# A decoder trunk: weight tiles of the GLU, gate and read-out projections loaded at other places of the GpSimd program

### Which function is being tuned?

```python
h = rms_norm(x, pre_mix_g)
proj = h @ w_in          # GLU value | GLU gate | r | k | v | small ranks | gate A | gate B
# A: conformer branch
u = u_val * sigmoid(u_gate)
c = silu(layer_norm(causal_depthwise_conv(u, conv_w) + conv_b))
o_a = c @ w_conv_out
# B: RWKV-7 branch; r, k, v, decay, a, g from the token-shifted columns of proj
def step(s, inp):
    r_t, w_t, k_t, v_t, kk_t, a_t = inp
    sk = einsum('bhvk,bhk->bhv', s, kk_t)
    s = s * w_t[:, :, None, :] - sk[..., None] * (kk_t * a_t)[:, :, None, :] + v_t[..., None] * k_t[:, :, None, :]
    return s, einsum('bhvk,bhk->bhv', s, r_t)
o_b = ((group_norm(y) + bonus) * g) @ w_rwkv_out        # the read-out
m = (sigmoid(gA) * o_a + sigmoid(gB) * o_b) @ w_out
x = x + rms_norm(m, post_mix_g)
x = x + rms_norm(square(relu(rms_norm(x, pre_ffn_g) @ w_ff_up)) @ w_ff_down, post_ffn_g)
```

### What does the change do?

Three loads of wide ring tiles (GLU tiles 0 and 1 and gate-B tile 0 in passes 1 to 3, gate-B 0 and 1 and GLU 0 in pass 0) are issued in blocks 4, 5 and 6 of the elementwise stage and no longer in blocks 5, 6 and 7, and ahead of the block's last GpSimd product instead of behind it. In passes 1 to 3 the two read-out tiles are issued at dense units 19 and 21 of the recurrence and no longer in the group norm (at its blocks 3 and 5); the first gate-A tile goes from its block 7 to its block 3.

```diff
@@ elem(p), GpSimd @@
                 G.tensor_tensor(out=QR[:, kc, 0:8, 64:128], in0=c64(Rx[s][:, 0:512]), in1=E[s][:, :, 1:65], op=ALU.mult).then_inc(*done("pool.R", p, kc))
+                if kc in (4, 5, 6):
+                    stage, i = (WIDE_FIRST if p == 0 else WIDE_LATER)[kc - 4]
+                    load(stage, p, i)
                 if kc < KC - 1:
                     q.wait_ge(*on("act.lo", p, kc, 1, len(segs(p)) - 1))
                     q.wait_ge(*on("dve.el:Q", p, kc))
                     G.tensor_tensor(out=kn[s][:, 0:n], in0=kn[s][:, 0:n], in1=wa[:, kc, 0:n], op=ALU.mult).then_inc(*done("pool.ba", p, kc))
-                if kc >= 5:
-                    stage, i = (WIDE_FIRST if p == 0 else WIDE_LATER)[kc - 5]
-                    load(stage, p, i)
                 if kc % 2 == 0 and kc + 4 < KC:
                     for k in range(3):
                         load("proj", p, ((kc + 4) // 2) * 3 + k)
@@ wkv(p), GpSimd @@
-            behind = {4: [("glu", 1)]} if p == 0 else {8: [("glu", 2), ("glu", 3)], 12: [("gateb", 1)]}
+            behind = {4: [("glu", 1)]} if p == 0 else {8: [("glu", 2), ("glu", 3)], 12: [("gateb", 1)], 19: [("ro", 0)], 21: [("ro", 1)]}
@@ rwkv(p), GpSimd, the loop over the group norm's blocks @@
                 if p > 0 and 2 <= kc < 7:
                     taps(p, kc + 1)
-                if p > 0 and kc in (3, 5, 7):
-                    load(*{3: ("ro", p, 0), 5: ("ro", p, 1), 7: ("gatea", p, 0)}[kc])
+                if p > 0 and kc == 3:
+                    load("gatea", p, 0)
```

### What does the profiler show before the change?

How to read it: one execution, slowest core, us unless ns; L and a number is a source line. 1 busy time by engine, 2 the same in 40 slices (tenths; PEclk the granted TensorE clock), 3 DMA queues, 4 the chain that set the end, 5 groups by cost and what they waited for, 6 DMA issues and landing times.

```text
span 2100.4 us, 55171 instructions; the slowest of 8 cores (2066.7 to 2100.4 us)
## 1 busy us (share of the span) xinstructions
PE 1741.0 (83%) x21892; PEld 973.5 (46%) x21892; DVE 969.5 (46%) x1538; ACT 997.0 (47%) x2032; POOL 439.0 (21%) x552
## 2 busy tenths in 40 slices
PE   3867767598799977789799977788799977789798
PEld 1436654254354435644444445543454445644443
DVE  2585514523431675435441674434440674445432
ACT  4755533543432844554442854544342844554421
POOL 4231132114100321121300321121300321122300
PEclk9888989699899989999999999999999998999999
DMA  7350145888585642177797632177797532177695
GB/s 142 45 86 4 24 102 119 157 191 138 123 156 90 141 76 43 24 144 154 147 172 132 147 63 43 24 140 147 135 187 138 142 70 43 24 146 156 118 164 119
DMA packets 89711, 231.91 MB, mean 110 GB/s; under 512 B 40115, under 2 KB 54451, under 8 KB 74069
## 3 DMA queue, kind: packets, MB, share of 16 engines
q0 software_dynamic: 33840, 171.39, 47.5%
q1 hardware_dynamic: 55621, 57.00, 9.4%
HBM read 375.07 MB, written 15.27 MB: 186 GB/s over the span
## 4 chain that ended last, share of the span: by engine, by line
PE 63%; issue 9%; DVE 9%; ACT 8%; DMA 7%; POOL 2%; SPq 0%; DVEq 0%; ACTq 0%; POOLq 0%
PE psall L491 20%; PE psall L917 11%; PE psall L888 9%; PE psall L833 3%; DMA wball<-w_wide 3%; PE psall L607 2%; DMA SH<-taps 2%; PE psall L587 2%; PE psall L558 2%; PE psall L858 1%; PE psall L877 1%; PE psall L571 1%; POOL SH L1741 1%; DVE SH L1428 1%; DMA SH<-SH 1%
## 5 line engine op out<-in xcount | busy, mean ns | idle before, releaser
L491 PE MATMUL psall<-hT,wball 128*128 128x512 bf16 (+2 forms) x2320 | 473.3, 359 | 35.8 <-DMA wball<-w_wide 19.3
L491 PEld LDWEIGHTS psall<-hT,wball 128*128 128x128 bf16 x2320 | 201.3, 101 | 265.9 <-issue 83.7
L917 PE MATMUL psall<-SH 128*128 128x512 bf16 (+1 forms) x1088 | 237.5, 379 | 0.0
L1466 DVE TENSOR_TENSOR SH<-psall,SH 128x512 bf16<-128x512 f32 x161 | 106.7, 687 | 193.1 <-ACT SH L1076 174.8
L888 PE MATMUL psall<-SH 128*128 128x512 bf16 (+1 forms) x1088 | 192.5, 338 | 1.0 <-ACT SH L1277 1.0
L917 PEld LDWEIGHTS psall<-SH 128*128 128x128 bf16 (+1 forms) x1088 | 106.0, 99 | 130.1 <-issue 5.9
L888 PEld LDWEIGHTS psall<-SH 128*128 128x128 bf16 x1088 | 89.7, 99 | 98.5 <-issue 4.5
L1079 ACT CAST SH<-psall 128x512 bf16<-128x512 f32 x161 | 95.6, 604 | 77.1 <-PE psall L587 77.0
L833 PE MATMUL psall<-SH 128*64 128x512 bf16 x1024 | 123.0, 394 | 10.3 <-DMA SH<-taps 10.1
L587 PE MATMUL psall<-SH 64*64 64x64 bf16 x4128 | 100.0, 198 | 28.5 <-issue 16.6
L1359 DVE SCALAR_TENSOR_TENSOR SH<-psall,pneg,SH 128x512 bf16<-128x512 f32 (+1 forms) x104 | 77.2, 742 | 94.1 <-ACT SH L965 79.4
(11 more groups left out here) (257 smaller groups left out, 3182.7 us busy)
## 6 DMA issues: line engine op xcount, KB each, us to landing
SH<-w_wide POOLq DMA_DIRECT2D x64, 1024.0 KB, 13.1
wball<-w_wide POOLq DMA_DIRECT2D x56, 1024.0 KB, 10.0
wball<-w_narrow POOLq DMA_DIRECT2D x52, 512.0 KB, 11.0
SH<-taps POOLq DMA_DIRECT2D x32, 512.0 KB, 9.0
xu<-x_p SPq DMA_DIRECT2D x22, 512.0 KB, 6.8
SH<-xu SPq DMA_DIRECT2D x64, 135.5 KB, 8.6
gain<-gains SPq DMA_DIRECT2D x16, 512.0 KB, 6.6
y_p<-SH SPq DMA_DIRECT2D x16, 512.0 KB, 2.7
```

The source lines that it names most:

```text
L491: m = P.matmul(psb[bs[si]][:, 0:c1 - c0], lhsT=w[:, k, oc * 128:(oc + 1) * 128], rhs=rhs[:, k, c0:c1], start=(k == 0), stop=(k == nk - 1))
L917: m = P.matmul(psb[ks[b]][0:r, :], lhsT=aT[:, fg * 8 + f, b * 128:b * 128 + r], rhs=w[:, f, :], start=(fg == 0 and f == 0), stop=(fg == 3 ...
L1466: V.tensor_tensor(out=zof(ci, lev), in0=zz, in1=zof(ci, lev - 1), op=ALU.add).then_inc(*done("dve.ZZ", p, ci, lev))
```

### How fast was the old version?

| | before |
|---|---|
| median of 3 runs | 2107.46 us (2099.99 to 2111.7) |
| profiled execution, its own time | 2101.76 us |
| its span (slowest core; cores 2066.7 to 2100.4) | 2100.4 us |
| TensorE busy | 1741.0 us (83%) |
| VectorE / ScalarE / GpSimd busy | 46% / 47% / 21% |
| chain that ended last | TensorE 63%, issue 9%, VectorE 9%, ScalarE 8%, DMA 7%, GpSimd 2% |
| of it: load of wide ring tiles / of taps | 3% / 2% |
| GpSimd's queue, share of the 16 DMA engines' span | 47.5% |

### What happened to the run time?

The kernel now needs 1.0% less time.

| | before | after |
|---|---|---|
| median, 4 runs each | 2103.97 us (2099.99 to 2111.7) | 2082.53 us (2082.11 to 2084.82) |
| ratio | | 0.9896, 95% interval 0.9862 to 0.9929 |
| cores of the profiled execution | 2066.7 to 2100.4 us | 2053.7 to 2080.8 us |
| TensorE busy | 1741.0 us | 1705.2 us, records missing |

The account below looks back on a forecast made before the run. The prediction had TensorE set the pace around the change. About 17 us from the earlier GLU tiles and 4 us from the convolution's taps made 21 us, so 2086 us, range 2073 to 2099.

Parts of the forecast that it names:

- that term: Start of the recurrence, passes 1 to 3: GLU tiles 0 and 1 land before use, 5 to 6.5 us per pass, say 17.
- the sum: Whole kernel: 17 us at the recurrence's start plus 4 us of the convolution's wait for taps, 21 us gained, 2086 us.
- The step that missed: Convolution: of 10.1 us waiting for taps, the wait on taps 5 stays, the one on taps 7 goes, 4 us gained.
- the slower case of the prediction: Convolution's start: read-out loads beside the copies delay it 9.7 us per pass, less 6 gained: 2118 us; chance 0.05.

### Why was the prediction right: the landing of two GLU tiles set the start of the recurrence?

**Main cause.** In passes 1 to 3 TensorE stood at the start of the recurrence until GLU tiles 0 and 1 had landed, 19.3 us in all on the slowest core of the kernel before; with these loads issued a block earlier that wait is gone. With the GLU and gate-B loads moved alone the kernel took 0.9912 of the time before (0.9892 to 0.9931), 18.6 us less. With no load moved, but the first four dense units reading weights that were already in SBUF, it took 0.9913 (0.9896 to 0.9931). So it is the wait for the tiles, and not the order of GpSimd's work, that makes nearly the whole gain.

**The size of that term.** The prediction took 5 to 6.5 us per pass, 17 in all, from when TensorE and VectorE would be done in pass 2: the 6.5 from VectorE's last operand for the scores, the 5 from the two GLU products behind it. In pass 2 the 15.5 us from the last head sum (TensorE's last matmul of the elementwise stage) to the first scores (the recurrence's first matmuls behind the four dense units) became 8.7 us, 6.8 us less. The scores do not wait for the products: after the change they started at 1225.05, 0.25 us behind the operand's end (1224.80), and the products at 1225.38. And VectorE was faster too: its product at the head of each of the last two blocks took 1.64 and 1.65 us before and 1.06 and 1.05 us after, as the last section tells. With the first four units on resident weights and VectorE as slow as before it was 9.3 us, so VectorE's part is 0.6 us. Over three passes and the mean of the cores, head sum to scores fell by 21.6 us. Of that 3.4 us came back inside the recurrence, between the first scores and the last state update, which the sum did not have. It came back (3.4 to 5.7 us) in each of the four kernels without the wait, and not (0.1 us) where the read-out and gate-A loads moved alone. So that 17 was as near to the 18.6 measured is in part luck.

**The clock.** A part of that gain is not idle time. The 16 matmuls behind the wait took 5.69 us, and the granted clock of that stretch was 0.67, of the stretch after it 1.00; without the wait the units run at 1.00 (views by stretch: TensorE, weight loads, VectorE, ScalarE and GpSimd busy, granted clock, DMA share, GB/s; first of the kernel before, then of the one after):

```profile
1228.00:1234.00 6.00, 5.44 (x16) 1.82 (x14) 3.89 (x6) 2.35 (x3) 0.04 (x1) 0.67 0.94 175
1234.00:1238.00 4.00, 3.50 (x16) 1.48 (x16) 0.69 (x1) 0.13 (x1) 0.00 (x0) 1.00 1.06 221
```
```profile
1217.00:1222.00 5.00, 4.90 (x22) 2.06 (x21) 3.77 (x6) 3.48 (x6) 3.48 (x5) 1.00 1.01 211
```

The 2.1 us between 5.69 and the undisturbed 3.61 us per 16 matmuls were in the prediction, which counted them with the wait.

**The step that missed.** The prediction kept the wait on the taps of block 5 (the gate-A tile would take the read-out tile's place ahead of them) and let the one on block 7's go, 4 us gained. On the slowest core every wait on taps of passes 1 to 3 went, block 5's too; over the eight cores these waits fell from 8.0 to 0.9 us, and the convolution became 9.6 us shorter. In pass 2 the gate-A tile was issued 4.3 us ahead of the taps of block 5 (1390.82, 1395.16), the read-out tile only 2.4 us (1399.91, 1402.36), and those taps landed in 8.6 us instead of 12.1.

But a cost that the sum did not have came in: the copies of the convolution's input landed 14.1 us after issue instead of 9.8 in pass 2, beside the two read-out tiles, and the stretch from the last state update to the convolution became 4.9 us longer over the three passes. In passes 1 and 3 that is the convolution's wait for the copies, 2.5 us in the mean of the cores and none before. In pass 2 no core waited for a copy; there TensorE stood longer ahead of the recurrence's last dense units (3.2 us instead of 1.4), as the last section tells. That leaves 4.7 us of the 9.6, near the 4 forecast by two errors that partly cancelled. With the read-out and gate-A loads moved alone the kernel took 0.9988 of the time (0.9974 to 1.0002), 2.5 us less. The late copies were the slower case of the prediction, right in kind and too large in size: it gave them a whole landing per pass, 9.7 us, and the stretch grew by 1.6 us per pass.

The Trainium skill, page "DMA: Bandwidth & Descriptors", section "Issuing engines are not separate DMA queues", has it that DMAs issued by different engines run on the same 16 DMA engines and interleave. The trace agrees: GpSimd's two tiles and SyncE's copies are on two queues, and the copies went from 9.8 to 14.1 us.

**What confirms it.** With the read-out tiles issued behind the last taps the copies landed in 9.3 us, the stretch ahead of the convolution was as short as before the change (19.2 us, 19.1), and the kernel took 0.9842 of the time before (0.9822 to 0.9861), where the change took 0.9896. The sum of the prediction (21 us) was close to the measured 21.4 us with 17 forecast for 18.6 measured and 4 for 2.5; each of the two terms had too small a gain and left out a cost.

**Left open.** Why the recurrence between the first scores and the last state update is 3.4 us longer without the wait ahead of it, these traces do not show. Pass 0 was 4.8 us longer in the mean of the cores, but that need not come from the change: with pass 0 left as it was, it was 5.0 us longer (the read-out and gate-A loads moved alone) and 6.0 us longer (the first units of passes 1 to 3 on resident weights). Each is one execution, and after the change pass 0's convolution alone ranged from 43.7 to 54.0 us over the cores.

### What carries over to other kernels?

Ahead of a stage that opens with a fresh weight tile, look up the tile's issue, not its landing: if its buffer is free well before the issuing engine comes to the load in its own order, move the issue up, and check which product of that engine then stands behind the load's wait. Before a bulk load is moved out of one crowded stretch, list what flies in the stretch that it goes to, on the other queues too: here 2 MB per pass lengthened the end of the recurrence by about half of what the convolution had won (4.9 of 9.6 us). A stage whose input comes by copies and whose successor needs weights gets the copies and taps first and the successor's tiles last, if these still land in time.

### What did the hardware show?

VectorE's product at the head of a block (two operands from SBUF, 512 columns) took 0.68 us in the first block of pass 2, with GpSimd idle beside it, and 1.05 to 1.65 us in later blocks of the same pass and kernel. What differs is GpSimd beside it. Before the change, at the head of pass 2's next to last block:

```profile
1218.08 0.59 POOL L1712 DMA_DIRECT2D wball<-w_wide  x1
1218.66 0.20 POOL L1731 COPY SH<-SH 128x8 f32<-128x8 f32 x1
1218.81 1.11 POOL L1737 TENSOR_TENSOR SH<-SH 128x512 bf16<-128x512 bf16 x1
```
```profile
1218.85 1.64 DVE L1416 TENSOR_TENSOR SH<-SH 128x512 f32<-128x512 bf16 x1
```

After it, where the load is no longer issued between GpSimd's two products:

```profile
1212.66 1.11 POOL L1737 TENSOR_TENSOR SH<-SH 128x512 bf16<-128x512 bf16 x1
```
```profile
1213.26 1.06 DVE L1416 TENSOR_TENSOR SH<-SH 128x512 f32<-128x512 bf16 x1
```

The two products overlapped by 1.07 us (1218.85 to 1219.92) and then by 0.51 us (1213.26 to 1213.77); the time of VectorE's fell by 0.58 us, about as much as the overlap. The 0.59 us that GpSimd takes to issue a load had pushed its product fully onto VectorE's. The Trainium skill, page "GPSIMD Engine Reference", section "1. Specifications", has GpSimd's SBUF interfaces shared with VectorE, with contention where VectorE's instruction has two SBUF inputs; the trace agrees, 1.06 beside 1.64 us. With the loads left in place and the wait for the tiles taken away, VectorE's product still took 1.64 and 1.65 us in the last two blocks, and the scores came 9.3 us behind the last head sum instead of 8.7.

Ahead of the last dense units of pass 2's recurrence TensorE stood idle with no releaser that the profile names: 1.4 to 1.8 us in the mean of the cores in the kernel before, with the GLU loads alone and with the read-out tiles behind the taps, but 3.2 us after the change and 3.4 us with the read-out and gate-A loads moved alone. In these five kernels each such gap of over 0.4 us ended 1.4 to 1.9 us behind the last 16 KB packet on the queue that the page calls `instruction`. So TensorE most likely waited for its own code there, held up by the two tiles; no run isolates it.
